# The low parts of 18 weight tiles: an adding DMA onto the negated high part, in place of a GpSimd subtraction

## What was changed

For the 18 tiles that were GpSimd's, ScalarE writes the negated high part into the slot of the raw tile (over the raw data, after it has made `w_hi` of it). Then a DMA on GpSimd's queue reads the same weight tile from HBM a second time and adds it onto the negated high part, so that raw minus high stands there. TensorE waits for that DMA's semaphore. GpSimd itself subtracts nothing any more. VectorE's 28 tiles are as before.

```diff
-POOL_LO = {TI[("x", n)] for n in range(N_B)} | {TI[(q, 2)] for q in QUADS} | {OUT0 + i for i in range(1, 15, 3)}
+DMA_LO = sorted({TI[("x", n)] for n in range(N_B)} | {TI[(q, 2)] for q in QUADS} | {OUT0 + i for i in range(1, 15, 3)})
...
+    w_rest_in = [sem(f"w_rest_in{s}") for s in range(SLOTS)]
...
     def lo_ready(t):
-        mine = t in POOL_LO
-        return (wlo_pool if mine else wlo_dve), sum((s in POOL_LO) == mine for s in SPLIT if s <= t)
+        if t in DMA_LO:
+            return w_rest_in[slot(t)], 16 * sum(slot(s) == slot(t) for s in DMA_LO if s <= t)
+        return wlo_dve, sum(s not in DMA_LO for s in SPLIT if s <= t)
...
     # GpSimd
         def split_until(t0, t1):
-            for t in sorted(POOL_LO):
+            for t in DMA_LO:
                 if t0 <= t < t1:
-                    eng.wait_ge(*hi_ready(t))
-                    eng.tensor_tensor(w_lo[:, slot(t), :], w_raw[:, slot(t), :], w_hi[:, slot(t), :].bitcast(F32),
-                                      ALU.subtract).then_inc(wlo_pool, 1)
+                    eng.wait_ge(minus_done, DMA_LO.index(t) + 1)
+                    eng.dma_start(w_lo[:, slot(t), :], w_tiles[t].bitcast(F32R), accum_op=ALU.add).then_inc(w_rest_in[slot(t)], 16)
...
     # ScalarE
                     act(w_hi[:, slot(s), :], w_raw[:, slot(s), :], ACT.Copy).then_inc(whi_done, 1)
+                    if s in DMA_LO:
+                        eng.wait_ge(*hi_ready(s))
+                        act(w_lo[:, slot(s), :], w_hi[:, slot(s), :].bitcast(F32), ACT.Copy, scale=-1.0).then_inc(minus_done, 1)
```

More of the change, by code:

```diff
@@ L199, in hybrid_mixer_kernel @@
     stat_done, sd_done, r_done, spread_done, rbc_done = map(sem, ("stat_done", "sd_done", "r_done", "spread_done", "rbc_done"))
-    whi_done, wlo_dve, wlo_pool, wdt_ready = map(sem, ("whi_done", "wlo_dve", "wlo_pool", "wdt_ready"))
+    whi_done, wlo_dve, minus_done, wdt_ready = map(sem, ("whi_done", "wlo_dve", "minus_done", "wdt_ready"))
     l_done, l_evac, h_done, q_done, t_done, o_done = map(sem, ("l_done", "l_evac", "h_done", "q_done", "t_done", "o_done"))
@@ L1012, in split_until @@
             for s in SPLIT:
-                if split[0] <= s <= t and s not in POOL_LO:
+                if split[0] <= s <= t and s not in DMA_LO:
                     eng.wait_ge(*hi_ready(s))
```

## The program it belongs to

```python
def hybrid_mixer(h, w_in, w_out, ...):
    proj = jnp.einsum('bld,dn->bln', h, w_in.astype(h.dtype))
    (a_b, a_c, a_x, a_z, b_z, b_x, b_bm, b_cm, b_dt, c_a, c_g, c_z) = jnp.split(proj, IN_SPLITS, axis=-1)
    y_a = a_b * causal_dwconv(a_c * a_x, conv_a_w) * jax.nn.silu(a_z)
    xbc = jax.nn.silu(causal_dwconv(jnp.concatenate([b_x, b_bm, b_cm], axis=-1), ssm_conv_w, ssm_conv_b))
    ...
    y_b = rmsnorm(y_b * jax.nn.silu(b_z), ssm_norm_g)
    ...
    y_c = jax.nn.silu(u) * jax.nn.silu(c_z)
    y = jnp.concatenate([y_a, y_b, y_c], axis=-1)
    return jnp.einsum('blm,md->bld', y, w_out.astype(y.dtype))

h = h + rmsnorm(hybrid_mixer(rmsnorm(h, pre_g[i]), ...), post_g[i])
```

## Where the time went without the edit

| | before |
|---|---|
| time, median of 2 runs | 288.82 us (286.32 to 291.31) |
| profiled execution | 285.13 us |
| its span, slowest core (core 4) | 283.4 us (cores 279.0 to 283.4) |
| TensorE busy | 259.8 us (92%) |
| VectorE busy | 231.8 us (82%) |
| ScalarE busy | 135.2 us (48%) |
| GpSimd busy | 70.0 us (25%) |
| DMA traffic | 39.88 MB, mean 141 GB/s |
| chain that ended last | PE 44%, DVE 39%, ACT 8%, issue 4%, DMA 3% |

### Its profile

How to read it: one execution, slowest core, us unless ns; L and a number is a source line. 1 busy time by engine, 2 the same in 40 slices (tenths; PEclk the granted TensorE clock), 3 DMA queues, 4 the chain that set the end, 5 groups by cost and what they waited for, 6 DMA issues and landing times.

```text
span 283.4 us, 4379 instructions; the slowest of 8 cores (279.0 to 283.4 us)
## 1 busy us (share of the span) xinstructions
PE 259.8 (92%) x1685; PEld 239.0 (84%) x1685; DVE 231.8 (82%) x431; ACT 135.2 (48%) x200; POOL 70.0 (25%) x48
## 2 busy tenths in 40 slices
PE   6699988999999999999999999969998999699681
PEld 6489678999899999999999979949986997588471
DVE  0697972897889858995997699699899869999973
ACT  2797440782697532111203524514323485978543
POOL 3037070003000500300300610430070033356903
PEclk9799995999999999999999999998999999999999
DMA  5999432404520560271272171181046028867912
GB/s 83 333 313 338 160 77 74 142 9 128 168 76 0 156 212 8 84 237 51 74 221 78 47 272 53 42 286 45 0 120 253 0 76 240 283 219 223 305 69 75
DMA packets 11253, 39.88 MB, mean 141 GB/s; under 512 B 1248, under 2 KB 1504, under 8 KB 11232
## 3 DMA queue, kind: packets, MB, share of 16 engines
q1 hardware_dynamic: 11232, 39.60, 43.8%
HBM read 39.07 MB, written 0.52 MB: 140 GB/s over the span
## 4 chain that ended last, share of the span: by engine, by line
PE 44%; DVE 39%; ACT 8%; issue 4%; DMA 3%; SPq 0%; DVEq 0%; ACTq 0%
PE ps L687 11%; DVE w_lo L1015 8%; DVE y_c L1302 7%; PE ps L659 7%; PE ps L658 7%; PE ps L657 7%; DVE xs L1071 5%; DVE h_lo L1024 4%; ACT w_hi L397 3%; DMA x_in<-x_chunk 3%; DVE x_in L1034 3%; DVE y_lo L1287 2%; PE ps L853 2%; DVE xr L1056 2%; PE ps L839 2%
## 5 line engine op out<-in xcount | busy, mean ns | idle before, releaser
L355 POOL TENSOR_TENSOR w_lo<-w_raw,w_hi 128x1024 fp32r<-128x1024 f32 x18 | 49.7, 2769 | 176.4 <-ACT w_hi L397 176.4
L657 PE MATMUL ps<-h_hi,w_hi 128*128 128x346 f32 (+4 forms) x240 | 80.8, 336 | 0.1
L658 PE MATMUL ps<-h_lo,w_hi 128*128 128x346 f32 (+4 forms) x240 | 78.0, 325 | 0.0
L659 PE MATMUL ps<-h_hi,w_lo 128*128 128x346 f32 (+4 forms) x240 | 78.0, 325 | 0.0
L1015 DVE TENSOR_TENSOR w_lo<-w_raw,w_hi 128x1024 fp32r<-128x1024 f32 x26 | 40.4, 1564 | 11.0 <-ACT w_hi L397 10.9
L657 PEld LDWEIGHTS ps<-h_hi,w_hi 128*128 128x128 f32 x240 | 46.2, 193 | 1.7 <-issue 1.2
L658 PEld LDWEIGHTS ps<-h_lo,w_hi 128*128 128x128 f32 x240 | 46.3, 193 | 0.3
L659 PEld LDWEIGHTS ps<-h_hi,w_lo 128*128 128x128 f32 x240 | 46.0, 192 | 0.4
L397 ACT ACTIVATE w_hi<-w_raw 128x1024 fp32r<-128x1024 f32 x44 | 44.1, 1046 | 3.0 <-DMA w_raw<-w_tiles 2.9
L471 ACT ACTIVATE xs<-xr,prm 128x694 f32<-128x694 f32 (+1 forms) x16 | 13.1, 821 | 66.9 <-DVE xr L1056 66.9
L1302 DVE SCALAR_TENSOR_TENSOR y_c<-u,prm,y_c 128x128 f32<-128x128 f32 x120 | 43.7, 431 | 0.0
(11 more groups left out here) (173 smaller groups left out, 362.3 us busy)
## 6 DMA issues: line engine op xcount, KB each, us to landing
w_raw<-w_tiles SPq DMA_DIRECT2D x62, 512.0 KB, 4.6
x_in<-x_chunk SPq DMA_DIRECT2D x2, 940.0 KB, 15.2
x_in<-x_chunk SPq DMA_DIRECT2D x2, 684.0 KB, 10.9
w_raw<-w_tiles SPq DMA_DIRECT2D x4, 256.0 KB, 8.0
x_in<-x_chunk SPq DMA_DIRECT2D x2, 456.0 KB, 7.7
pg<-post_g SPq DMA_DIRECT2D x1, 512.0 KB, 7.6
x_tm<-x_own SPq DMA_DIRECT2D x1, 512.0 KB, 8.4
out<-ob SPq DMA_DIRECT2D x2, 256.0 KB, 2.2
```

The costliest lines, as they stand in the source:

```text
L355: eng.tensor_tensor(w_lo[:, slot(t), :], w_raw[:, slot(t), :], w_hi[:, slot(t), :].bitcast(F32), ALU.subtract).then_inc(wlo_pool, 1)
L657: mm(dst, hi, h_hi[:, k, a:a + w], start=(k == 0), stop=False)
L658: mm(dst, hi, h_lo[:, k, a:a + w], start=False, stop=False)
L659: last = mm(dst, lo, h_hi[:, k, a:a + w], start=False, stop=(k == KD - 1))
```

## Timing with the edit

The kernel now needs 6.2% more time.

| | before | after |
|---|---|---|
| time, median | 289.52 us (284.50 to 291.60, 10 runs) | 304.60 us (302.58 to 309.56, 11 runs) |
| profiled execution, time | 285.13 us | 304.07 us |
| span, slowest core | 283.4 us (core 4) | 302.3 us (core 5) |
| TensorE / VectorE busy | 259.8 / 231.8 us | 267.5 / 203.2 us |
| ScalarE / GpSimd busy | 135.2 / 70.0 us | 154.1 / 36.3 us |

The ratio after to before is 1.0625, 95% interval [1.0563, 1.0687]: slower. It lies outside the predicted range.

A forecast was written before the change was run, and what follows sets the result against it. Most of the kernel was taken as bound by TensorE, the end by VectorE's chain. A gain of 6 to 8 us less 4 to 6 back left some 2 us gained on 288: 286 us, range 277 to 300.

The forecast's parts named there:

- the two forces: Whole kernel: VectorE relieved of GpSimd's subtractions, 6 to 8 us gained, against the second transfer's latency, 4 to 6 us back.
- the relief: Mainly the kernel's end: taking 18 subtractions off GpSimd speeds VectorE's operations on the chain, giving back 6 to 8 us.
- 1.3 us at three or four places and 2 to 4: VectorE's chain near the end: 1.3 us back at each slow subtraction, 2 to 4 us at the y_lo group.
- one stretch, from 120 to 145 us: TensorE busy for all 25.00 us there at full clock, so the cost of GpSimd's subtraction is hidden.
- the split runs some 10 us ahead of its use and hides it: Long stages: the split's lead of some 10 us hides the new path's latency of 5.7 us or more.
- the transfer priced as a plain load: Changed tiles: 512 KB lands in 4.6 us like a plain load; 5.7 us or more with ScalarE's 1.04 us pass.
- the strongest way to the other side: Projection stages and output projection: adding at half rate lands after 9 to 10 us; about 299 us; slower by over 2%: 0.33.
- the output projection, 4 to 6 us with the crowding: Output projection: slots turn over in about eight tiles, and late tiles and competing loads cost 4 to 6 us.
- 2 to 6 us for a late tile once or twice: Output projection: each late tile holds TensorE for 2 to 6 us, once or twice in effect because waits overlap.

## Looking back

### Why the prediction was wrong

The main cause of the measured slowdown (289.5 to 304.6 us) is the adding transfer: it lands too late for the tiles whose lead is short, TensorE stands still for it, and then runs on at a lower clock. With the transfer left out and only the negated high part made, the kernel took 276.7 us; with the full adding transfer 304.6. By the middle of cores 4 to 7 (median of their spans, over all executions) the two are 266.6 and 300.0 us, and the kernel before 281.7. Those 33.4 us divide by what the runs changed: 8.1 for having any transfer there (an adding one of an eighth of the size: 274.7 us), 7.7 for going to a whole tile by plain copy (282.4 us), 17.6 for adding instead of copying (300.0 us). Against them stand the 15.1 us that GpSimd's freedom gave; the difference is the measured loss of 18.3. Another order of taking things away could divide them otherwise.

Step by step:

- **Right: the two forces.** Relief of VectorE against latency of the transfer was the contest, and the halo stages hid the transfer: the last of them took 22.17 us before and after.
- **Under-sized: the relief, 6 to 8 us foreseen.** It was 15.1 us by the middle of cores 4 to 7 (281.7 to 266.6 with the transfer left out and ScalarE's 18 passes kept; 289.3 to 276.7 by the slowest core). The forecast counted slow VectorE operations on the chain from 225 us on; its own terms (1.3 us at three or four places and 2 to 4) add up to 5.9 to 9.2, not to 6 to 8. For that end it was about right: the last x stage and the output projection of core 5 came down by 2.9 us each. It called the rest bound by TensorE after one stretch, from 120 to 145 us, and missed two other places. The stages of x tiles 5 and 6 took 23.2 and 23.8 us and came down to 20.6 and 21.0; there GpSimd's two subtractions lie beside the convolution taps (eight taps: 4.32 us beside them, 2.18 alone). And 3.3 us came before x tile 4, most of them at the head of the kernel, where GpSimd's first subtraction lay beside two operations that TensorE waits for (3.4 us beside it, 1.3 without).
- **Wrong: "the split runs some 10 us ahead of its use and hides it".** True of the halo stages, false from x tile 4 on. Ahead of x tile 6 the path before had only 4.2 us of slack (GpSimd done at 183.25 us, tile taken at 187.41), because ScalarE comes to these tiles only after a convolution tap, and in the new path two adding transfers leave 3 us apart. The landing took 8.8, 9.1 and 9.7 us for x tiles 5, 6 and 7, and TensorE waited 2.6, 3.0 and 3.4 us. With ScalarE's passes in these three stages moved ahead of the tap, the waits were gone and the kernel took 294.1 us, 10.5 less (282.8 by the middle of cores 4 to 7, 17.2 less and 1.1 above the kernel before).
- **Wrong: the transfer priced as a plain load, 4.6 us, or 5.7 with ScalarE's pass of 1.04 (the two add up to 5.6).** It landed after 7.4 us at the median. That an adding transfer moves at half the rate of a copy and outlasts the lead in the projection stages was named as the strongest way to the other side and priced at 299 us; that mechanism is the one that the runs showed, with a chance of 0.33 on record for any slowdown of over 2%. Copying in place of adding took 291.7 us, so the addition alone cost 12.9 (17.6 by the middle of cores 4 to 7). The DMA engines were held 3.1 us for an added tile and 1.7 for a copied one, 1.76 times and not twice. It foresaw a microsecond or two of waiting in each of seven stages and 6 us in the output projection; on core 5 TensorE waited 12.4 us in four stages and 10.2 in the output projection, and the clock was not in the price.
- **Left out: the clock.** From the start of x tile 4's stage on, core 5 took 155.8 us after the change and 120.4 with the transfer left out, 35.4 more. Its waits for the transfer account for 22.6; the other 13 or so are TensorE's own work, which got slower: in these five stages the same products keep it busy for 132.8 us after the change and for 118.8 with the transfer left out, at a granted clock of 0.83 to 0.92 in the last four stages instead of 0.96 to 1.00. With ScalarE's passes moved ahead of the tap, the three stages that lost their waits had 1.00 again.
- **Under-sized: the output projection, 4 to 6 us with the crowding.** It took 41.2 us on core 5 against 31.5 before and 28.6 with the transfer left out, with one wait of 7.5 us and DMA engines 81% busy. The forecast's own terms, 2 to 6 us for a late tile once or twice, allow 2 to 12. With GpSimd subtracting these five tiles again it took 32.1, and the kernel 296.3 us (290.6 by the middle of cores 4 to 7, 9.4 less than the change as it was).

The sum of the forecast was thus 6 to 8 less 4 to 6; the measured one is 15.1 less 33.4.

The change helps where the lead is long: with the adding transfer for x tiles 0 to 4 alone, the kernel took 282.7 us, 0.9919 of before [0.9884, 0.9954], because GpSimd's first subtraction no longer lies beside VectorE's work at the head of the kernel (two operations there took 3.4 us beside it and 1.3 without it). Three things were not run: the earlier order of ScalarE's passes together with GpSimd's subtraction in the output projection; that order in the kernel before; and a kernel with the clock held fixed. That the waits bring the clock down is read from the two going together, in both directions, and not from a run that parts them.

### What to carry to other kernels

A path that replaces a 2.5 us operation by a pass of 1.1 us and a landing of 5 to 10 us is priced tile by tile against its lead, and the lead is read where it is shortest: here the same change was free in the halo stages and cost 3.6 to 12.5 us in each of the last five, against the kernel with no transfer. Where the lead is short, first see whether the transfer can be issued earlier. Price an adding transfer on the DMA engines as a load and three quarters, and a wait of TensorE as itself plus what the clock takes after it. GpSimd was busy for a quarter of the kernel, and taking its subtractions away was still worth 15 us, since VectorE's operations beside it had taken up to twice their time.

### What the runs showed of the hardware

- **An adding DMA from HBM onto SBUF held the DMA engines 1.76 times as long per byte as a copy** on the same queue: 3.06 us of all 16 engines for 512 KB, 1.74 for the copy. With the transfers issued earlier the figure was 3.05. An adding one landed on core 5 after 5.3 us at the least and 9.7 at the most; the copy's least was 4.0. The Trainium skill (DMA: Bandwidth & Descriptors, Anatomy of one DMA — SWDGE (gpsimd) path) has a fit of 2.0 us plus bytes over 436 GB/s, by which my estimate for 512 KB is 3.2 us; with eight cores loading, neither form came down to it, and the measurement decides.
- **A small one is not quick either:** 64 KB of addition landed after 4.4 us at the median, 2.5 at the least.
- **GpSimd's issue** took 0.87 us for an adding transfer and 0.53 for a plain one.
- **TensorE's clock fell to half for some microseconds around the end of a wait of 3 us.** The first rows of x tile 6 on core 5 after the change, and the clock in the stretch behind them (same columns as the stages):

```profile
190.36 0.66 PE L663 MATMUL ps<-h_hi,w_hi 128*128 128x348 f32 x1 [3.03 <-DMA w_lo<-w_tiles]
190.82 0.49 PE L664 MATMUL ps<-h_lo,w_hi 128*128 128x348 f32 x1
191.11 0.49 PE L665 MATMUL ps<-h_hi,w_lo 128*128 128x348 f32 x1
```

```profile
192.00:196.00 4.00, 4.00 (x15) 4.00 (x15) 0.47 (x1) 0.00 (x0) 0.00 (x0) 0.50 0.36 97
196.00:200.00 4.00, 4.00 (x26) 3.98 (x26) 2.71 (x8) 0.00 (x0) 0.00 (x0) 0.93 0.00 0
```

A clock of 0.50 is the 1.2 GHz level; a product of 348 columns starts every 0.29 us there, and the 24 of this first chunk take 6.7 us. From 196.6 us on they start every 0.16 us again, at the 2.4 GHz level. Before the change, a wait of 2.2 us ahead of the same tile was followed by 1.00, and the same 24 products took 3.9 us: this one fall cost 2.8 us on top of the wait. Behind the wait of 2.6 us ahead of x tile 5 the clock fell too, from 1.00 in the first microsecond to 0.50 from 166.3 to 168.3 us.
